# A Mamba-style scan among weight products: sums of heads six ahead, pair outputs taken a step later

## The edit

The sum of a head (`decays`) is issued six heads ahead on TensorE (five before); the other engines still take it five ahead. TensorE opens a group one head step sooner. VectorE adds a pair's output to the skip term in the next head step, behind that step's differences and product, rather than at the end of the odd head's step. ScalarE squares the gated pair in the odd step behind. The sum of squares of the second group (group 1) is made at head 20 rather than head 17. `ring_order` follows TensorE's order.

```diff
--- before.py
+++ after.py
@@ -146,7 +146,7 @@
 
 CORE_FILL = [(2, "z", 3), (5, "z", 4), (8, "z", 5), (11, "z", 6), (14, "out", 0), (17, "out", 1), (20, "z", 7),
              (23, "out", 2), (27, "out", 3)]
-GROUP_SUM_AT = {11: (0, 1), 17: (1, 1), 27: (2, 1)}
+GROUP_SUM_AT = {11: (0, 1), 20: (1, 1), 27: (2, 1)}
 
 
 def core_steps():
@@ -347,16 +347,16 @@
             yield "turn", ("dt", 18)
         if m == SCAN_FROM:
             yield from group(0)
-            for h in range(AHEAD):
+            for h in range(AHEAD + 1):
                 yield ("dec", h), ("exp", 2 * h + 1)
     for h in range(SSD_HEADS):
         g, i = divmod(h, GROUP_HEADS)
         if h == OUT_FROM - 2:
             yield "banks", (0, 1, 2, 3)
-        if i == GROUP_HEADS - AHEAD - 1 and g + 1 < SSD_GROUPS:
+        if i == GROUP_HEADS - AHEAD - 2 and g + 1 < SSD_GROUPS:
             yield from group(g + 1)
-        if h + AHEAD < SSD_HEADS:
-            yield ("dec", h + AHEAD), ("exp", 2 * (h + AHEAD) + 1)
+        if h + AHEAD + 1 < SSD_HEADS:
+            yield ("dec", h + AHEAD + 1), ("exp", 2 * (h + AHEAD + 1) + 1)
         for what, n in CORE_STEPS.get(h, ()):
             if what == "z":
                 yield ("in", CONV_TILES + n), ("z", n + 1)
@@ -832,10 +832,10 @@
             def ssd_scan():
                 for h in range(SSD_HEADS):
                     g, i = divmod(h, GROUP_HEADS)
-                    if i == GROUP_HEADS - AHEAD - 1 and g + 1 < SSD_GROUPS:
+                    if i == GROUP_HEADS - AHEAD - 2 and g + 1 < SSD_GROUPS:
                         open_group(g + 1)
-                    if h + AHEAD < SSD_HEADS:
-                        decays(h + AHEAD)
+                    if h + AHEAD + 1 < SSD_HEADS:
+                        decays(h + AHEAD + 1)
                     for what, k in CORE_STEPS.get(h, ()):
                         if what == "z":
                             m = CONV_TILES + k
@@ -1352,8 +1352,8 @@
                         open_group(g + 1)
                     if h + AHEAD < SSD_HEADS:
                         decays(h + AHEAD)
-                    if h and h % 2 == 0:
-                        gated_square(h // 2 - 1)
+                    if h >= 3 and h % 2:
+                        gated_square((h - 3) // 2)
                     if h in SILU_AT:
                         silu_group(SILU_AT[h])
                     for what, k in CORE_STEPS.get(h, ()):
@@ -1900,6 +1900,8 @@
                         differences(h + AHEAD)
                     if h + AHEAD - 1 < SSD_HEADS:
                         times_cb(h + AHEAD - 1)
+                    if h and h % 2 == 0:
+                        pair_y(h // 2 - 1)
                     for what, k in CORE_STEPS.get(h, ()):
                         if what == "z":
                             ahead(UNIT_OF["w_ssd_in", CONV_TILES + k] + LEAD - 1)
@@ -1907,8 +1909,7 @@
                             ahead(UNIT_OF["w_ssd_out", k] + LEAD - 1)
                         else:
                             group_norm(k)
-                    if h % 2:
-                        pair_y(h // 2)
+                pair_y(XS_TILES - 1)
                 for n in OUT_REST:
                     if n == OUT_REST[1]:
                         group_norm(SSD_GROUPS - 1)
```

## What the kernel has to compute

```python
a_cs = jnp.cumsum(dA, axis=-1)
seg = a_cs[..., :, None] - a_cs[..., None, :]
lmat = jnp.where(tril, jnp.exp(jnp.where(tril, seg, -jnp.inf)), 0.0)
cb = jnp.einsum("bclgn,bcsgn->bgcls", Cm, Bm)
y_diag = jnp.einsum("bgrcls,bcsgrp->bclgrp", cb[:, :, None] * lmat, x_dt)
...
y = y_diag + y_off + xs * d_skip.reshape(G, R)[:, :, None]
yg = (y * jax.nn.silu(z)).reshape(b, s, G, SSD_D_INNER // G)
yg = rmsnorm(yg, 1.0).reshape(b, s, SSD_D_INNER) * norm_g
return yg.astype(xn.dtype) @ out_w
```

## Where the time went without the edit

| | before |
|---|---|
| median of 3 runs | 1083.94 us (1082.19 to 1085.73) |
| profiled execution: its own time, its span | 1085.8 us, 1084.2 us |
| PE busy | 1032.9 us (95%) |
| PEld busy | 980.6 us (90%) |
| DVE busy | 858.1 us (79%) |
| ACT busy | 689.4 us (64%) |
| POOL busy | 81.8 us (8%) |
| mean granted TensorE clock | 0.982 |

### Profiler output for the unedited kernel

The page is one execution under the profiler, slowest core; times in us unless marked ns, Lnnn a source line. Parts: engine busy times, 40 slices in busy tenths (PEclk is TensorE's granted clock), DMA queues, the critical chain, the costliest instruction groups (busy, mean ns, idle before and its releaser), DMA issues.

```text
span 1084.2 us, 21491 instructions
## 1 busy us (share of the span) xinstructions
PE 1032.9 (95%) x8365; PEld 980.6 (90%) x8365; DVE 858.1 (79%) x1792; ACT 689.4 (64%) x1363; POOL 81.8 (8%) x101
## 2 busy tenths in 40 slices
PE   5999999899999999999899999999999998999995
PEld 4999888798999999889799999999988898988895
DVE  5998888879999887778679998898866657866654
ACT  4667776667555556677577555556866676766762
POOL 0000022230000001111012000001000002000001
PEclk9999999999999999999899999999999998999998
DMA  7454332355877763434226987754433424443401
GB/s 286 165 218 160 128 104 96 136 216 215 306 272 272 264 225 135 159 115 138 97 98 257 367 313 270 272 201 156 181 128 118 118 81 159 158 140 131 118 1 40
DMA packets 51092, 190.03 MB, mean 175 GB/s; under 512 B 3888, under 2 KB 28720, under 8 KB 30128
## 3 DMA queue, kind: packets, MB, share of 16 engines
q1 hardware_dynamic: 50992, 188.66, 48.4%
HBM read 187.59 MB, written 1.05 MB: 174 GB/s over the span
## 4 chain that ended last, share of the span: by engine, by line
PE 75%; DVE 9%; issue 9%; ACT 4%; POOL 1%; DMA 0%; POOLq 0%; ACTq 0%; DVEq 0%
PE bank L669 74%; DVE w_lo L1712 3%; PE bank L1079 2%; DVE arena L1976 1%; ACT w_hi L1185 1%; DVE h_lo L1748 1%; POOL arena L2424 1%; POOL arena L2433 1%; ACT L1173 0%; ACT arena L1468 0%; DVE arena L1931 0%; DMA xT<-x 0%; DVE arena L2387 0%; DVE arena L1951 0%; DVE xT L2391 0%
## 5 line engine op out<-in xcount | busy, mean ns | idle before, releaser
L669 PE MATMUL bank<-h_hi,w_hi 128*128 128x256 f32 (+1 forms) x1544 | 445.4, 288 | 5.8 <-ACT h_hi L1214 2.8
L669 PE MATMUL bank<-h_hi,w_lo 128*128 128x256 f32 (+1 forms) x1544 | 438.2, 284 | 5.5 <-DVE w_lo L1712 5.5
L669 PE MATMUL bank<-h_lo,w_hi 128*128 128x256 f32 x1544 | 439.6, 285 | 1.7 <-DVE h_lo L1748 1.7
L1712 DVE TENSOR_TENSOR w_lo<-raw_sb,w_hi 128x1024 fp32r<-128x1024 f32 (+1 forms) x297 | 360.2, 1224 | 62.2 <-ACT w_hi L1185 60.7
L1185 ACT ACTIVATE w_hi<-raw_sb 128x1024 fp32r<-128x1024 f32 (+1 forms) x297 | 308.2, 1050 | 55.7 <-PE bank L669 55.6
L669 PEld LDWEIGHTS bank<-h_hi,w_hi 128*128 128x128 f32 x1544 | 294.4, 191 | 19.3 <-issue 13.9
L669 PEld LDWEIGHTS bank<-h_hi,w_lo 128*128 128x128 f32 x1544 | 295.6, 191 | 7.3 <-DVE w_lo L1712 7.3
L669 PEld LDWEIGHTS bank<-h_lo,w_hi 128*128 128x128 f32 x1544 | 295.4, 191 | 2.7 <-DVE h_lo L1748 2.4
L669 PE MATMUL bank<-g_hi,w_hi 128*128 128x256 f32 x672 | 194.3, 289 | 3.5 <-DVE g_lo L1769 2.5
L669 PE MATMUL bank<-g_lo,w_hi 128*128 128x256 f32 x672 | 191.3, 285 | 0.0
L669 PE MATMUL bank<-g_hi,w_lo 128*128 128x256 f32 x672 | 191.2, 285 | 0.0
(11 more groups left out here) (202 smaller groups left out, 1217.5 us busy)
## 6 DMA issues: line engine op xcount, KB each, us to landing
raw_sb<-w_up SPq DMA_DIRECT2D x44, 1024.0 KB, 4.9
arena<-w_ada SPq DMA_DIRECT2D x24, 1024.0 KB, 6.2
raw_sb<-w_down SPq DMA_DIRECT2D x22, 1024.0 KB, 4.9
raw_sb<-w_ssd_in SPq DMA_DIRECT2D x20, 1024.0 KB, 4.9
raw_sb<-w_qz SPq DMA_DIRECT2D x20, 1024.0 KB, 4.8
raw_sb<-w_ssd_out SPq DMA_DIRECT2D x8, 1024.0 KB, 4.8
raw_sb<-w_attn_in SPq DMA_DIRECT2D x8, 1024.0 KB, 4.8
raw_sb<-w_out SPq DMA_DIRECT2D x32, 256.0 KB, 3.8
```

Of the source, the lines that this page charges most:

```text
L669: return pe.matmul(out, lhsT, rhs, start=start, stop=stop, skip_group_check=True)
L1712: dve.tensor_tensor(lo_of(v), raw_of(v), hi_of(v).bitcast(F32), ALU.subtract).then_inc(sem("wlo"), 1)
```

## A guess before measuring

The prediction took TensorE to bound the kernel almost everywhere, with about 8 us of waits in the scan; most delays being swallowed before the seventh output tile, it summed 1083.9 + 1.1 = 1085.0 us, range 1082.0 to 1089.0.

## Measured

New time over old: 1.0069, so slower.

| | before | changed |
|---|---|---|
| median of 7 runs each | 1086.15 us (1082.19 to 1087.66) | 1091.44 us (1089.99 to 1096.75) |
| ratio, changed to before | | 1.0069, 95% interval 1.0050 to 1.0087 |
| profiled execution: its own time, its span | 1085.8 us, 1084.2 us | 1090.73 us, 1089.1 us |
| TensorE waits between 95 and 222 us (waits in the trace) | 7.8 us | 11.9 us |
| first output tile of the scan starts | 154.38 us | 162.37 us |

The change made the kernel slower: by 0.7%, or about 7.5 us of 1086, if one goes by the ratio with its interval (5.4 to 9.4 us), which is used here; the two medians lie 5.3 us apart. The two profiled executions lie 4.9 us apart: 8.4 us at the first residual of the next layer, of which 3.5 us went again later, for instance where the kernel before ran part of the time at the lower clock (granted 0.93 against 1.00 from 500 to 550 us).

The account below looks back on a forecast made before the run.

Parts of the forecast that it names:

- The step that failed: Scan from head 12 on: only four PSUM banks turn round; six sums ahead bring them back one use too soon.
- pair 6 waits for pair 5's eviction: Before the first output tile: eviction moves from 152.3 to about 155.0 us, so that tile starts 1.6 us later.
- third output tile 4.5 us late: Head 17's step: group opening and head 23's sum, needing head 22's bank, move the tile from 163.2 to near 167.7 us.
- tile z14 1.2 us late: Behind the output tiles: the opening's time, about 1.7 us, is no longer spent there; z14 starts about 1.2 us late.
- head 27's sum waits about 2 us for head 26's bank: Late in the scan: the sum of head 27 waits another 2 us or so for head 26's bank.
- the chain in front of the seventh output tile: VectorE and ScalarE, from head 26's differences: keeps its length, swallows most delay; the tile at 195.0 us moves 0.6 to 1.5 us.
- moving the second group's sum gives back 1.1 us: Scan, squares of group 1: moving their sum gives back TensorE's 1.1 us wait.
- The rival that was named: VectorE's sums ready sooner shorten its chain, eviction and group waits go: about 1081 us; faster by over 0.3% given 0.12.

## Review

### Why the prediction was wrong

The forecast was 1085.0 us, range 1082.0 to 1089.0, most likely no difference over 0.3%. The kernel took 1091.44 us and came out 0.69% slower (interval 0.50 to 0.87%), outside the range given.

**The main cause is head 5's sum, made before the last six weight tiles instead of in head 0's step.** Its bank is then held all through those tiles: VectorE reads it in head 0's step, behind the splits and convolutions of those tiles, and ScalarE has a table load of 1.28 us ahead of its exponential. Head 6's sum and then the opening of group 1 follow the six tiles; the opening is the eighth use of the eight-bank ring after head 5's sum, so TensorE stands still for 5.07 us, from about 116.3 to 121.4 us. The work behind it runs at a lower clock (granted 0.58 from 121.4 to 126.4 us; 1.00 from 120 to 125 us in the kernel before). From the group opening to the next z tile it takes another 5.07 us (121.41 to 126.48); with head 5's sum put back and all else of the change kept, the same instructions took about 3.2 us (from 114.56 us to a sum that started at 117.46 and is worth some 0.3 us). So the clock adds about 1.9 us, and 5.07 + 1.9 = 7.0 us. Head 8's sum, 0.3 us, now also stands ahead of that z tile, in head 2's step, which starts 7.5 us late, counted from the start of head 0's sum. That the timed kernel is slower by 7.5 us too is partly luck: the medians differ by 5.3 us, and by the timed runs about 4.8 of the 7.5 us hang on that one sum, since putting it back leaves a smaller wait for the same bank. With only that sum put back the changed kernel took 1088.68 us, 0.25% over the kernel before instead of 0.69%; with only that sum moved, the kernel before took 1092.08 us and was 0.45% slower, with the same wait of 5.07 us in its trace.

**The step that failed** is the forecast's reading of where banks can be short. It said that "from head 12 on only four PSUM banks turn round, and with six sums ahead they come back one use too soon", and worked the rotation out from there; of heads 0 to 11, with eight banks, it had no term at all: what the move costs there was put at nothing without a reason, and the waits that it went by were read from 150 us on. The measured cost there is the 5.07 us wait and 1.9 us of lower clock. The trace before has no wait of TensorE at that place, but that says nothing of how near one is: the exponential of head 5 came at 119.75 us in the kernel before too, and was harmless only because the bank had been taken at 114.72 us and was next wanted at 120.97 us, 0.85 us after the exponential's end. The forecast speaks of "six sums ahead" and not of the sum that the diff puts ahead of the six tiles, a bank held for six tiles' time.

**The rest of the forecast, point by point.** It can be held against the run in which head 5's sum alone was put back (1088.68 us), since this is the kernel that the forecast in fact described. Starts of tiles are counted from the start of head 0's sum, since the traces have drifted by up to 1.5 us until there.

- The first z tile, in head 2's step, was 2.1 us late already, 1.75 us of it a wait for head 5's bank again, and with the lower clock behind that wait (0.66 from 120 to 125 us) the z tile of head 5's step was 3.7 us late and that of head 11's 4.0 us; the forecast had no term for that.
- Forecast: pair 6 waits for pair 5's eviction, first output tile 1.6 us late. The wait is there, 2.05 us, and the tile was 3.2 us late, but not by that wait: TensorE had been 4.0 us late ahead of it. The kernel before waited there as well, 0.82 us for a z tile's bank and 1.64 us for the same eviction:

```profile
150.85 0.38 PE L669 MATMUL bank<-acs_parts,sel 64*128 64x256 f32 x1 [0.82 <-ACT arena L1304]
152.87 0.38 PE L669 MATMUL bank<-acs_parts,sel 64*128 64x256 f32 x1 [1.64 <-DVE arena L1879]
```

- Forecast: third output tile 4.5 us late (163.2 to 167.7 us), with a sum that needs the bank of head 22. It was 5.2 us late, 2.0 us more than the first. TensorE did not wait for head 22: the 2.0 us are the opening of group 3 and head 23's sum (165.85 to 167.88 us), which TensorE now runs ahead of this tile.
- Forecast: tile z14 1.2 us late. It was 1.8 us late.
- Forecast: head 27's sum waits about 2 us for head 26's bank. It waited 2.61 us, with a lower clock behind it (0.50 from 185 to 190 us, 1.00 in the kernel before).
- Forecast: most is swallowed by the chain in front of the seventh output tile, which moves by 0.6 to 1.5 us. It moved by 3.1 us. The chain no longer set that tile: the kernel before waited 2.53 us for the split that ends it, and with head 5's sum put back, as in the changed kernel, the tile starts without a wait. Behind the 2.61 us wait the fifth and sixth tiles had taken 7.6 us rather than 5.9, so TensorE came last.
- Forecast: moving the second group's sum gives back 1.1 us. Its wait went, and moved alone it made the kernel before 0.27% faster (interval 0.10 to 0.45%), more than that wait.

**The rival that was named**, a shorter chain on VectorE that ends near 1081 us, did not come: from head 26's differences to the seventh output tile it was 12.66 us before (182.34 to 195.00) and 13.43 us after (189.52 to 202.95). The second figure is the path of TensorE and no longer that of the chain: VectorE itself waited 1.30 us for TensorE at 201.86 us.

What is left, 2.7 us over the kernel before once head 5's sum is back, goes away when head 26's exponential is also made a step sooner on VectorE and ScalarE (ratio 1.0000, interval 0.9986 to 1.0013), and partly when pair 5 is evicted in its old place (1.0010, interval 0.9997 to 1.0023; its gain over 1.0025 is within the noise). How they share the 2.7 us isn't settled, and in both traces the 1.75 us wait at the first z tile still stands, with the next z tile 3.6 us late. The parts of the change weren't all run alone. The sixth sum with all evictions in their old places wasn't tried. Later evictions without the sixth sum can't be: by the bank rotation group 3's opening then pushes head 23's sum onto pair 8's bank, which VectorE would free only behind head 23's differences, so that each engine would wait for the other for good.

The page "PSUM — Partial Sum Buffer" of the Trainium skill (section "Engine vs sequencer instructions") says that the queues of ScalarE and VectorE are strictly first in, first out, and that matmuls start and complete in program order. The traces agree: VectorE's differences of head 5 stood behind 2.6 us of a split and a convolution at 116.59 to 119.15 us, though their input had long been there, and TensorE ran none of its later matmuls in the 5.07 us.

### What to carry to other kernels

When one engine is given a longer lead over others in a shared ring, go through the ring from its first use, prologue included: for each slot ask who frees it, at what place in that engine's order, and what the owner wants in it next. A slot filled before a long stretch of other work and freed only behind it is held for all that time: here TensorE stood still for 5.07 us, though the ring had eight slots. And a trace without waits shows only that no slot came late, not by how much: read the time of the release beside the time of the next use.

### What the runs showed that was not expected

- A wait cost TensorE more than itself. Behind the 5.07 us wait, in the changed kernel and in the kernel before with head 5's sum moved, 0.50 and 0.61 were granted from 120 to 125 us, and 0.77 over 115 to 130 us. Behind the wait of 1.75 us at the same place it was 0.66 and 0.89, and the two tiles that followed took 7.4 us rather than 5.9.
- The same again later in the changed kernel, but not in every run: between its first and seventh output tile TensorE waited 2.60 us, where the kernel before waited 1.10 + 1.72 + 2.53 = 5.35 us, and yet it won nothing back there (8.0 us late at the one, 8.0 at the other). Behind the 2.60 us wait its fifth and sixth output tiles took 7.6 us (193.29 to 200.92 us, granted clock 0.66 from 190 to 200 us); in the kernel before they took 5.9 us (182.38 to 188.26 us, granted 1.00). With head 5's sum put back and pair 5 evicted in its old place the same wait of 2.60 us was followed by tiles of 5.9 us at granted 1.00. So the length of a wait alone doesn't tell whether the clock falls behind it.
